# Rows of the slot table for the first two expert tiles from products on TensorE

**Profile.** One profiled execution on the slowest core, in us unless ns is written; L12 is line 12 of the kernel. 1 busy time (PEld: TensorE's weight loads), 2 busy tenths in 40 slices (PEclk: granted clock), 3 DMA queues, 4 the chain that ended last, 5 costly groups with the idle time before them and its releaser, 6 DMA issues.

```text
span 1229.3 us, 13787 instructions
## 1 busy us (share of the span) xinstructions
PE 1041.1 (85%) x4580; PEld 487.4 (40%) x4581; DVE 425.8 (35%) x959; ACT 183.6 (15%) x374; POOL 146.7 (12%) x254
## 2 busy tenths in 40 slices
PE   5999879459998999479999999998991899899880
PEld 4644544423332333154554655544451333333320
DVE  1998644621111111343524434351235111111116
ACT  1013340111111111111211112110010111111110
POOL 1012100120110010011303122020002101100100
PEclk9999889569998999779999999998985999999995
DMA  9713372928999999872837628269331689999934
GB/s 333 278 53 118 104 283 108 380 76 325 418 422 421 421 423 391 284 257 102 301 127 257 239 91 337 69 237 386 156 150 69 248 325 422 421 422 423 422 145 132
DMA packets 81935, 325.03 MB, mean 264 GB/s; under 512 B 8679, under 2 KB 17575, under 8 KB 73557
## 3 DMA queue, kind: packets, MB, share of 16 engines
q1 hardware_dynamic: 59469, 259.69, 53.7%
q0 software_dynamic: 16800, 47.96, 10.8%
q10 hardware_dynamic: 5616, 16.71, 4.1%
HBM read 301.04 MB, written 35.23 MB: 274 GB/s over the span
## 4 chain that ended last, share of the span: by engine, by line
PE 66%; DMA 19%; DVE 8%; issue 2%; SPq 2%; ACT 2%; POOL 1%; ACTq 0%; POOLq 0%; DVEq 0%
PE ps L1821 15%; PE ps L1736 14%; DMA scratch<-in_w_e_up_dram 9%; PE ps L1760 6%; DMA ring<-in_w_e_down_dram 6%; PE ps L2175 5%; PE ps L2076 5%; PE ps L1867 4%; PE ps L1859 2%; PE ps L2030 2%; SPq L554 2%; PE ps L2097 1%; DMA ring<-in_w_in_a_dram 1%; PE ps L2086 1%; PE ps L1679 1%
## 5 line engine op out<-in xcount | busy, mean ns | idle before, releaser
L1736 PE MATMUL ps<-ring,scratch 128*64 128x512 f32 x768 | 179.2, 621 | 17.2 <-DMA ring<-in_w_e_up_dram 11.2
L1821 PE MATMUL ps<-xT,ring 128*128 128x320 f32 x640 | 180.2, 441 | 1.5 <-ACT xT L861 0.8
L1821 PEld LDWEIGHTS ps<-xT,ring 128*128 128x128 f32 x640 | 122.5, 193 | 59.9 <-issue 12.0
L1344 DVE SCALAR_TENSOR_TENSOR scratch<-scratch,ps 64x512 f32<-64x512 f32 x38 | 28.4, 747 | 323.7 <-ACT scratch L887 323.7
L1736 PE MATMUL ps<-scratch 128*64 128x512 f32 x448 | 103.0, 614 | 10.8 <-DMA scratch<-in_w_e_up_dram 9.5
L1736 PEld LDWEIGHTS ps<-ring,scratch 128*64 128x64 f32 x768 | 55.8, 143 | 122.5 <-issue 109.9
L1760 PE MATMUL ps<-ring,scratch 128*64 128x512 f32 x384 | 87.1, 595 | 6.9 <-DMA ring<-in_w_e_down_dram 5.2
L1439 DVE SCALAR_TENSOR_TENSOR scratch<-scratch 128x256 f32<-128x256 f32 x240 | 74.8, 389 | 0.4 <-DVE scratch L1420 0.2
L887 ACT ACTIVATE scratch<-ps 64x512 f32<-64x512 f32 x38 | 22.4, 590 | 284.7 <-PE ps L1736 284.7
L1736 PEld LDWEIGHTS ps<-scratch 128*64 128x64 f32 x448 | 32.2, 141 | 70.8 <-issue 60.2
L2175 PE MATMUL ps<-ring,scratch 128*128 128x512 f32 x128 | 58.2, 617 | 0.8 <-issue 0.8
(11 more groups left out here) (342 smaller groups left out, 1044.6 us busy)
## 6 DMA issues: line engine op xcount, KB each, us to landing
ring<-in_w_e_gate_dram SPq DMA_DIRECT2D x22, 2048.0 KB, 19.8
ring<-in_w_e_up_dram SPq DMA_DIRECT2D x22, 2048.0 KB, 25.0
ring<-in_w_e_down_dram SPq DMA_DIRECT2D x22, 2048.0 KB, 29.4
scratch<-in_w_e_gate_dram SPq DMA_DIRECT2D x10, 2048.0 KB, 23.2
scratch<-in_w_e_up_dram SPq DMA_DIRECT2D x10, 2048.0 KB, 28.0
scratch<-in_w_e_down_dram SPq DMA_DIRECT2D x10, 2048.0 KB, 34.2
ring<-in_w_in_c_dram SPq DMA_DIRECT2D x8, 2048.0 KB, 11.9
ring<-in_w_in_a_dram SPq DMA_DIRECT2D x5, 2048.0 KB, 21.6
```

The source lines that it names most:

```text
L1344: dve.scalar_tensor_tensor(hid[HALF[hf], :], sg[HALF[hf], :], tabf[HALF[hf], bass.ds(i, 1), 2], ps[HALF[hf], B_GU + hf, :], ALU.mult, ALU. ...
L1736: ins = pe.matmul(ps[HALF[hf if j else 1 - hf], B_GU + hf, :], xgT[:, k, HALF[hf]], e_slot(3 * n + j)[:, k * D_FF:(k + 1) * D_FF], start=k ...
L1821: ins = pe.matmul(bank(j)[:, 0:TOK], w[:, k, k0:k0 + P], xT[:, k, :], start=k == 0, stop=k == KD - 1)
```

**Timings so far.**

| what | value |
|---|---|
| time, median of three | 1231.44 us |
| profiled execution, its time / its span | 1231.35 us / 1229.3 us |
| TensorE busy | 1041.1 us (85%) |
| VectorE busy | 425.8 us (35%) |
| GpSimd busy | 146.7 us (12%) |
| granted TensorE clock, mean | 0.915 |
| six table scatters, layer 1 / layer 2, first issue | 242.28 / 936.53 us |
| copy of row numbers for the first gather, layer 1 / layer 2 | 253.17 / 947.37 us |
| first expert product, layer 1 / layer 2: start, length | 261.29, 9.11 / 955.36, 8.53 us |
| DMA rate from 370 to 460 us | 421 GB/s |

**Computes.**

```python
def _moe(x, w_router, b_router, wg, wu, wd):
    xt = x.reshape(-1, D_MODEL)
    probs = jax.nn.softmax((xt @ w_router).astype(F32), axis=-1)
    ...   # best group of 4 experts, then the two best experts in it
    w = w / jnp.sum(w, -1, keepdims=True)
    gates = jnp.sum(jax.nn.one_hot(e_idx, N_EXPERTS) * w[..., None], axis=1)
    y = jnp.zeros_like(xt)
    for e in range(N_EXPERTS):                       # 16 experts
        hid = jax.nn.silu(xt @ wg[e]) * (xt @ wu[e])  # 1024 -> 512
        y = y + gates[:, e:e + 1] * (hid @ wd[e])     # 512 -> 1024
    return y.reshape(x.shape)
```

**Modification.** The slots of all tokens are compared with the numbers 0 to 255 on VectorE, which gives matrices of ones and zeros, 128 slots wide, for the first two tiles. TensorE multiplies them with the entries (held as f32, less 4096, so that an empty slot comes out as 4096 after the sum and is out of bounds). VectorE copies the products out of PSUM into columns 0 and 1 of `tab`. The scatters and the read of the table, now without these two columns, stand behind the first gather. Both constant tables grow, `gen` by 24 columns and `pln` by 256.

```diff
 def experts_pool(pool, l):
     pool.wait_ge(S["x_done"], 6 * l + 3)
     pool.memset(xg, 0.0).then_inc(S["xg_clear"], 1)
     pool.memset(tab[:, MAX_PAIRS, :], NOWHERE).then_inc(S["xg_clear"], 1)
-    pool.wait_ge(S["entries"], l + 1)
-    pool.wait_ge(S["empty_in"], 32)
-    for t in range(3):
-        for c in range(2):
-            pool.indirect_dma_start(
-                out=table[l], ...
-    pool.wait_ge(S["rows_in"], 96 * (l + 1))
-
-    pool.dma_start(tab[:, 0:MAX_PAIRS, :]...).then_inc(Q["tab_in"], 16)
-    pool.wait_ge(Q["tab_in"], 16)
     ...
     pool.sem_inc(Q["yb_open"], 1)
+    await_read(pool, ("slots", l, 0))
     gather(0, first=True)
+    pool.wait_ge(S["entries"], l + 1)
+    pool.wait_ge(S["empty_in"], 32)
+    for t in range(3):
+        for c in range(2):
+            pool.indirect_dma_start(
+                out=table[l], ...
+    pool.wait_ge(S["rows_in"], 96 * (l + 1))
+
+    pool.dma_start(tab[:, FIRST_TILES:MAX_PAIRS, :]...).then_inc(Q["tab_in"], 16)
+    await_read(pool, ("slots", l, 1))
+    gather(1)
+    pool.wait_ge(Q["tab_in"], 16)
     last = last_pair(pool, l)
-    gather(1)
     with pool.Fori(0, last) as i:
 ...
 def experts_dve(dve, link, l):
     ...
     for c in range(2):
         dve.tensor_tensor(ef[:, :, c, 2], col(6 + c), col(8), ALU.mult).then_inc(S["entry_set"], 1)
+        link(dve.tensor_tensor(ent_f[:, :, c, 2], col(6 + c), col(8), ALU.mult))
     ...
     flat = r1[:, 9:11, :]
+    for i in range(FIRST_TILES):
+        iota = pcol("slots")[:, i * P:(i + 1) * P].unsqueeze(1).unsqueeze(1).broadcast_to([P, 2, 3, P])
+        dve.tensor_tensor(slot_hot[i], flat.unsqueeze(3).broadcast_to([P, 2, 3, P]), iota, ALU.is_equal).then_inc(S["slots_set"], 1)
+    dve.wait_ge(S["slots_set"], FIRST_TILES * (l + 1))
     ...
     dve.sem_inc(S["entries"], 1)
+    for i in range(FIRST_TILES):
+        j = ("slots", l, i)
+        await_full(dve, j)
+        link(dve.tensor_scalar(tab[:, i, 0:2], bank(j)[:, 0:2], float(BEYOND), None, ALU.add))
+        link(dve.tensor_copy(tabf[:, i, 2:3], bank(j)[:, 2:3]))
+        dve.sem_inc(read(j), 1)
     ...   # the plan follows, up to plan_ready; then the loop over tiles
-    hidden(0, 1)
+    hidden(0, 1, read_back=False)      # no wait for tab_in
     turned(1)
-    hidden(1, 0)
+    hidden(1, 0, read_back=False)
 ...
 def experts_pe(pe, l, turn_x):
     ...
     ins.then_inc(full(("rank", l)), 1)
+    for i in range(FIRST_TILES):
+        j = ("slots", l, i)
+        pe.wait_ge(S["slots_set"], FIRST_TILES * l + i + 1)
+        claim(pe, j)
+        for n, (c, t) in enumerate(itertools.product(range(2), range(3))):
+            ins = pe.matmul(bank(j)[:, 0:4], slot_hot[i][0:SZ[t], c, t, :], ent_f[0:SZ[t], t, c, :], start=n == 0, stop=n == 5)
+        ins.then_inc(full(j), 1)
```

More of the change, by code:

```diff
@@ L9 @@
+import itertools
 import math
@@ L56 @@
 NOWHERE = 1 << 20
+BEYOND = 4096
+FIRST_TILES = 2
 GATE_AT = [(0, 12), (0, 26), (1, 8)]
@@ L91 @@
 GEN, GEN_W = layout(("ident", P), ("before", P), ("ones", P), ("eidx", 3 * N_EXP), ("gidx", 3 * N_GRP),
-                    ("cuts", CUTS))
+                    ("cuts", CUTS), ("ent", 24))
 PLN, PLN_W = layout(("earlier", N_EXP * N_EXP), ("upto", N_EXP * N_EXP), ("seq", MAX_CHUNKS), ("pairs", MAX_PAIRS), ("from", MAX_PAIRS),
-                    ("whose", N_EXP))
+                    ("whose", N_EXP), ("slots", FIRST_TILES * P))
 TBA, TBA_W = layout(("cos", 3 * 8), ("sin", 3 * 8), ("mask", P), ("smask", 4 * N_SAMPLE), ("pair", N_SAMPLE),
@@ L124, in host_tables @@
     put(pln, PLN, "from", np.tile(np.arange(MAX_PAIRS) * float(P), (P, 1)))
+    put(pln, PLN, "slots", np.tile(np.arange(FIRST_TILES * P), (P, 1)))
     put(pln, PLN, "whose", np.tile([expert_at(n) for n in range(N_EXP)], (P, 1)))
@@ L173, in host_tables @@
     entry[..., 1] = np.arange(2)[None, None] * TOK + tok
+    ent = np.zeros((P, 3, 2, 4), f)
+    ent[..., 0:2] = entry[..., 0:2] - BEYOND
+    put(gen, GEN, "ent", ent)
     empty = np.zeros((P * MAX_PAIRS, 4), np.int32)
@@ L246, in build @@
                   ("experts", MAX_PAIRS), ("lngb", 2048), ("ptmp", N_EXP * N_EXP), ("hotp", N_EXP * N_EXP),
-                  ("high", 0), ("yy1", 3 * D), ("yy0", 3 * D, "xg"), ("pln", PLN_W, "xg", PLN_AT))
+                  ("high", 0), ("yy1", 3 * D), ("yy0", 3 * D, "xg"), ("pln", PLN_W, "xg", PLN_AT),
+                  ("slots0", 6 * P, "sg"), ("slots1", 6 * P, "y"))
         def gcol(name):
@@ L341, in plan_router @@
             for n, name in enumerate([("xTm", l, t, i) for t in range(3) for i in range(2)] +
-                                     [("lgt", l), ("rank", l)]):
+                                     [("lgt", l), ("rank", l)] + [("slots", l, i) for i in range(FIRST_TILES)]):
                 plan(name, n % 8)
@@ L432, in build @@
                  plan_in yy_in0 yy_in1 yy_in2 yy_asked cw_in u_set pe_met x_kept xg_clear
-                 os_half""".split()
+                 os_half slots_set""".split()
         S = {n: sem(n) for n in names}
@@ L509, in build @@
         tabf = M["tab"].rearrange("p (i w) -> p i w", i=MAX_PAIRS + 1)
+        ent_f = gcol("ent").rearrange("p (t c w) -> p t c w", t=3, c=2)
+        slot_hot = [M[n].rearrange("p (c t s) -> p c t s", c=2, t=3) for n in ("slots0", "slots1")]
         yy = [M[n].rearrange("p (t d) -> p t d", t=3) for n in ("yy0", "yy1")]
@@ L695, in experts_pool @@
             pool.memset(tab[:, MAX_PAIRS, :], NOWHERE).then_inc(S["xg_clear"], 1)
-            pool.wait_ge(S["entries"], l + 1)
-            pool.wait_ge(S["empty_in"], 32)
-            for t in range(3):
-                for c in range(2):
-                    pool.indirect_dma_start(
-                        out=table[l], out_offset=bass.IndirectOffsetOnAxis(ap=slot_i[0:SZ[t], t, c:c + 1], axis=0),
-                        in_=entry[0:SZ[t], t, c, :], in_offset=None).then_inc(S["rows_in"], 16)
-            pool.wait_ge(S["rows_in"], 96 * (l + 1))
-            pool.dma_start(tab[:, 0:MAX_PAIRS, :].rearrange("p i w -> p (i w)"), table[l].rearrange("(p i) w -> p (i w)", i=MAX_PAIRS)).then_inc(Q["tab_in"], 16)
-            pool.wait_ge(Q["tab_in"], 16)
             pool.wait_ge(S["xg_clear"], 2 * (l + 1))
@@ L734, in experts_pool @@
             pool.sem_inc(Q["yb_open"], 1)
+            await_read(pool, ("slots", l, 0))
             gather(0, first=True)
+            pool.wait_ge(S["entries"], l + 1)
[3 more added lines that the diff above has]
+                    pool.indirect_dma_start(
+                        out=table[l], out_offset=bass.IndirectOffsetOnAxis(ap=slot_i[0:SZ[t], t, c:c + 1], axis=0),
+                        in_=entry[0:SZ[t], t, c, :], in_offset=None).then_inc(S["rows_in"], 16)
+            pool.wait_ge(S["rows_in"], 96 * (l + 1))
+            pool.dma_start(tab[:, FIRST_TILES:MAX_PAIRS, :].rearrange("p i w -> p (i w)"),
+                           table[l].rearrange("(p i) w -> p i w", i=MAX_PAIRS)[:, FIRST_TILES:, :].rearrange("p i w -> p (i w)")).then_inc(Q["tab_in"], 16)
+            await_read(pool, ("slots", l, 1))
+            gather(1)
+            pool.wait_ge(Q["tab_in"], 16)
             last = last_pair(pool, l)
-            gather(1)
             with pool.Fori(0, last) as i:
@@ L1338, in turned, with hidden @@
                 dve.tensor_copy(xgT[:, 4:8, :], ps[:, B_TR + 1, :].rearrange("p (k s) -> p k s", k=4)).then_inc(Q["xd_done"], 1)
-            def hidden(i, hf):
+            def hidden(i, hf, read_back=True):
                 dve.wait_ge(Q["silu_done"], i * 2 + (hf + 1))
-                dve.wait_ge(Q["tab_in"], 16)
+                if read_back:
+                    dve.wait_ge(Q["tab_in"], 16)
                 dve.scalar_tensor_tensor(hid[HALF[hf], :], sg[HALF[hf], :], tabf[HALF[hf], bass.ds(i, 1), 2],
```

**Forecast.** Expert stages wait for the slot table; after the change the plan limits the first product, 4.7 us earlier. Two layers, 2 x 4.7 less about 2 for the clock, give 7.5 us: 1223.9 us, range 1220.5 to 1227.5.

**Outcome.** Run time stayed within half a per cent, down by 0.3%.

The changed kernel takes 1229.36 us (median of 14 runs, 1226.61 to 1233.11) against 1232.17 us for the kernel before (14 runs). The ratio is 0.997, 95% interval 0.9959 to 0.998: faster by 2.5 to 5.1 us, or 0.2 to 0.4%. I had forecast 1223.9 us, 7.5 us less than the 1231.44 us known then. The ratios leave out executions in a slower state, here one of the kernel before in the experiments (2225.78 us).

What follows compares the result with a forecast made beforehand.

Steps and rivals of the forecast that it cites:

- 4.7 less about 1: Each layer's expert stage: first product 4.7 us earlier, less clock loss; both layers together 2 x 4.7 less about 2.
- The table through DRAM is on the path, and its first gather moves by 8.5 us: First layer's expert stage: the first gather's row-number copy comes at about 244.7 instead of 253.17, 8.5 us earlier.
- The scatters and the second gather were out of the way: Expert stage, behind the first gather: scatters and second gather finish some 4 us before they are wanted.
- The plan becomes the limit of the expert product: VectorE, first layer: plan starts 3.4 us late and limits the first expert product to 256.6, 4.7 us earlier, not 8.5.
- The products take 1.5 us a tile: TensorE's slot-table products: 1.5 us a tile, as L1694 does; the plan behind them ends at about 254.6.
- 2 us from the plan's end to the expert product: First layer: plan ends at about 254.6, and the first expert product can start at 256.6.
- the 4.7 us forecast for the product's start: First layer: first expert product starts at 256.6 instead of 261.29, 4.7 us earlier, limited by the plan.
- The clock takes 0 to 1.8 us back in each layer: First expert product: after a 5 us gap the clock may rise later against the product, costing 0 to 1.8 us per layer.
- the forecast's 4.4: First layer before the change: the clock rose about 4.4 us into the first expert product.
- The earlier start moves the whole stage: Expert stage: weights stream unbroken at 421 GB/s, the first product releases the first reload, so an earlier start moves everything.

**Why the gain was 2.8 us and not 7.5.**

The main cause: the plan on VectorE, not the gather, starts the expert stage once the table is quick, and it had to wait for both tiles' products, which take 2.95 us each, not 1.5. The change gained 0.76 and 0.73 us up to the first reload of weights in its two stages, where 4.7 less about 1 was forecast. With the second tile's rows copied out of PSUM behind the plan, and the PSUM banks and TensorE's wait for that copy moved to suit, 3.7 and 3.8 us were gained there against before, and the kernel took 0.990 (0.9875 to 0.9925) of the time of before where the change has 0.997 (0.9959 to 0.998). Where traces are compared below, times are counted from a mark, the start of the layer's rank product in the router, for the traces are shifted by some us against each other.

- **The table through DRAM is on the path, and its first gather moves by 8.5 us: right, 7.7 measured.** The copy of the row numbers went from 253.17 to 245.46 us, and the first turned rows from 257.80 to 250.19. The scatters and the second gather were out of the way, as forecast: the second tile's rows were turned at 269.72 with no wait.
- **The plan becomes the limit of the expert product: right.** It waits 7.93 us with its rows turned, until VectorE's copy behind the plan.
- **"The products take 1.5 us a tile", and so the plan ends at 254.6 us: this step failed.** The row it was read from, the router's rank sum with x6 in 1.57 us, is three calls of a f32 matmul, for each call leaves two weight loads and two matmuls in the trace. A tile has six calls, so twelve: 24 for both tiles in 5.91 us, 246 ns each. VectorE waited 0.99 us for the first product, since it had other slot arithmetic to do meanwhile, but it could read the second only at 247.91 us, where products of 1.5 us would have been through at 245.0. The plan ended at 257.44 instead of 254.6. With the second tile's rows copied behind the plan, the expert product started 22.97 us after the mark, against 25.87 in the changed kernel. With only the first tile made by products it started at 22.99, though the second compare was gone as well; so this wait, and not the second compare, was the price.
- **2 us from the plan's end to the expert product: 2.6 measured** (257.44 to 260.06). The plan's end was 2.8 us late against the forecast, of which 0.15 is the shift of this trace (marks at 234.04 before, 234.19 after). Both terms make 3.3 us, the difference between the 4.7 us forecast for the product's start and the 1.4 us found (25.87 against 27.25 us after the mark).
- **The clock takes 0 to 1.8 us back in each layer: right, but the sum took about 2 us for both and it was 1.1.** The first products took 9.73 and 8.98 us instead of 9.11 and 8.53, or 0.6 and 0.45 us more. (In the trace before, the clock rose 4.1 us into the first product, at 265.4 less 261.29; the forecast's 4.4 counts from the window's start at 261.0.) With 28 transposes, which nothing reads, in the idle time ahead of it, the product took 7.09 us in the first layer, and 8.78 in the second.
- **The earlier start moves the whole stage: right.** Counted from the mark, the first layer's reloads came 0.76 us earlier at the first, 0.66 near 350 us and 1.39 at the last, though one group near 417 us came 0.49 later; the loads for the next output projection were still 0.79 us ahead (issued at 730.81, 731.45 before). In the second layer it was 0.73 at the first reload and 1.20 at the last. The weight stream ran at 425 GB/s from 370 to 460 us, as before at 421.
- **The measured 2.8 us is more than the 1.5 us up to the first reloads.** In the traces the two stages give 0.8 and 1.4 us to their ends. Two places outside them were quicker as well, by 1.4 us in the second layer's output projection (granted clock 0.82 before, 0.96 after, from 838 to 850 us) and by 0.9 us just ahead of the second router (0.63 before, 0.90 after, over 4 us). Whether that follows from the change or from chance isn't settled. The kernels with the second tile's rows copied behind the plan, with one tile from products, and with 28 transposes had both (34.2 to 34.3 us in the first place, against 35.8 before and 34.4 after); the one with the copy behind the plan and 20 transposes had neither (36.0).

The Trainium skill's page "TensorE: Matmul & The Clock Gate", in "LDWEIGHTS (loading the stationary operand)", says that the load's time follows the columns of the stationary operand, not its rows. The trace agrees: in the products for the first two tiles the stationary operands have 64 or 128 rows and 128 columns, and all their loads are recorded with 285 to 338 ns:

```profile
L1729 PEld LDWEIGHTS ps<-gen_sb,scratch x48: 285/333/338, 242.0 to 938.5; 128*128 128x128 f32 x32, 64*128 64x128 f32 x16
```

Its formula gives an estimate of 107 ns a load for 128 columns, and 1.3 us for a tile's twelve; here, in f32 at the lower clock, the pitch is 246 ns, and the measurement decides.

The same page's "HAM oscillation — how this bites in real kernels" says that idle gaps between bursts throw TensorE back to the lower clock, again and again. The kernel with 28 transposes shows it in its second layer: after 4.19 us of idle time at 1.00 the clock had a mean of 0.57 over the next 4 us, and the product took 8.78 us instead of 7.09. The length of the last gap doesn't tell all: after 3.53 us in the first layer the clock stayed up, and with 20 transposes and the second tile's rows copied behind the plan it fell in the second layer, though no gap behind the transposes was longer than 1.79 us.

**What to carry to other kernels.**

When a wait is taken off a path, work out what ends second, and put what the change adds to that engine, where it isn't needed yet, behind what the stage waits for: the second tile's two small copies cost 3 us in each layer for their place in VectorE's order alone. Read the price of an instruction from a row by counting the calls behind its "x": a f32 matmul here is two loads and two matmuls (12 calls are x24), while a transpose is one (28 calls are x28). And don't make more of a short cut than the stage needs first; one tile took 0.990 of the time of before, as two did with the second one's rows copied behind the plan.

**What the runs showed of the hardware.**

- A f32 product with 4 columns took 246 ns for each 128-column load and matmul at granted clock 0.50, hardly less than one with 16 columns (1.57 us for six, 262 ns). TensorE was loading weights for 5.82 of these 5.91 us.
- The granted clock fell behind TensorE's gaps here, not in them, and not behind every one. After a gap of 3.53 us a product ran in full at 1.00 (7.09 us), after 4.19 us the clock was still 1.00 during the gap and fell in the product, and with gaps of 1.79 and 1.25 us ahead of the first and second product it fell in the second. Which idle time brought it down isn't shown.
- The whole kernel's time has parts that vary with no change in them: the rank product of the first layer started between 234.04 and 237.73 us in the six traces, and between 234.19 and 237.73 in the five whose code is the same up to there. One such place is 165 to 185 us, where the granted clock was 0.74 in the traces before and after the change, and 0.66 with one tile and with 28 transposes.
